# An exponential ahead of a copy in the attention rounds, and the w_out split rearranged

## Chip, cores and metric

The kernel runs on one core of one Trainium2 chip. The metric is device time in microseconds (us). The five engines of a core run their own instruction queues, each in program order, and meet through semaphores: TensorE (PE in the profile), VectorE (DVE), ScalarE (ACT), GpSimd (POOL) and SyncE (SP, which here only starts transfers).

## The reference, cut to what matters

One encoder layer for two groups of tokens, a prompt of 256 and a sample of 1024, width 1024, 8 attention heads of 64. The change touches the attention and the projection behind it:

```python
s = einsum('...qc,...kc->...qk', q, k) * HEAD_DIM ** -0.5 + bias   # windows of three dilations
p = exp(s - max(s)); den = sum(p)
o = einsum('...qk,...kc->...qc', p / den, v)      # branches merged by their denominators
mix = concatenate([attn, gmlp]) @ w_out           # (tokens, 1024) @ (1024, 1024)
x = layer_norm(alpha * x + mix)
```

Behind it follow the router, the top-k of 16 experts and the experts' matrices, which the change does not touch.

## The kernel before

**Stages.** A first stage (to about 315 us of the span) turns x, projects it and computes the gMLP half. Then the attention runs (315 to 517 us), then the w_out product with the first layer norm, tile by tile of 128 tokens, then the router, and from about 697 us the 16 experts.

**Two parts.** A float32 matrix is split into a high part (a rounding copy to fp32r) and a low part (whole minus high, `low(...)`, line 1316). Three products high*high, high*low and low*high replace one. w_out is held as 8 units of 128x1024, `wout[:, k, :]`, used in `W_ORDER` 4, 5, 6, 7, 0, 1, 2, 3. ACT makes high parts (`wout_high`, line 1123), DVE low parts (`wout_low`). The raw units lie at 43008 words, the parts in two blocks at 0 and 37888.

**Rounds.** The sample's attention is computed in 32 rounds R, four per head (r = R % 4), each for two tiles of 128 queries; the full 1024x1024 scores are formed and the mask is in the bias. In the round r = 1 the prompt's short tile of the head is scored as well. Work is a software pipeline over rounds, and each engine's order is written out by hand:

- PE in round R: `turn_inverse(R - 2)` (line 743, transposes the reciprocals of the denominators into PSUM bank 7); `scores(R)` (lines 701 and 707, in r = 1 also the short scores into bank 7, lines 721 and 722, which wait for `over_copy(R - 2)`); `values(R - 2)` (line 763, 32 matmuls that read both turned probability tiles of round R - 2 and so wait for both their copies); short values (774); then `turn_probs` of the two tiles of R - 1 (line 729, 8 transposes each; in r = 3 four more of the short tile go before them).
- ACT in round R: `over_copy(R - 2)` (line 1106, the turned reciprocals from bank 7 to SBUF), the exponential of tile 0 of R (line 1085), the copies of the two turned tiles of R - 1 from PSUM to SBUF (line 1076), the exponential of tile 1, in r = 1 the two short exponentials (1097).
- DVE in round R: bias and row minimum of the two score tiles (line 1391; two buffers `scored`, so a tile waits for the exponential two tiles back), reciprocals (1429, 1432), the scaling of the values (`attended`, line 1447), and splits of the next head's q and k (1422).

Six PSUM banks go round in pairs through the uses "scores" and "turned", each waiting for the use three places back.

**w_out before.** SP loads units 4 and 5 early, 6 and 7 and then 0 to 3 during the last head. ACT makes high 4 in round 28 and high 5 in round 30, and the other six behind the last `over_copy`. DVE makes low 4 in round 30, low 5 after `cat_low(0)` in the tail, and the other six behind the last `attended`. The product of the first token tile (`mix(0, 0)`, line 602) waits unit by unit for `s_ol`, the count of low parts; only DVE raises it.

Of the kernel before, what the change touches and what calls it, by code (L numbers as in the profile page):

```python
# [8 lines left out]
F32R = mybir.dt.float32r  # L9
# [7 lines left out]
D = 1024  # L17
KT = D // P
# [4 lines left out]
HEADS, HD = 8, 64  # L23
# [71 lines left out]
def build(nc, a, outs):  # L95
# [10 lines left out]
    with ExitStack() as ctx:  # L106
        def sem(name):
            return ctx.enter_context(nc.semaphore(name))

        psum = ctx.enter_context(nc.psum_tensor("banks", [P, 8, 512], F32))  # L110
        HI, LO = 0, 1

        def place(name, start, *shape, dt=F32):


            with ExitStack() as alone:
                if start:
                    alone.enter_context(nc.sbuf_tensor(name + "_below", [P, start], F32))
                return alone.enter_context(nc.sbuf_tensor(name, [P, *shape], dt))[(slice(None),) * (1 + len(shape))]
# [43 lines left out]
        lpart = place("logit_parts", 27904, P)  # L163
        addup = place("sum_of_four", 28032, EXPERTS)
        x_again = place("x_again", 16384, 2, D)
        wout_front = place("wout_parts_front", 0, 8, D, dt=F32R)
        wout_back = place("wout_parts_back", 37888, 8, D, dt=F32R)
        catT = place("catT_parts", 28672, 2, 2, KT, P, dt=F32R)
        ax1 = place("ax1", 8192, 2, D)
        resid = place("resid", 10240, 2, D)  # L170
# [72 lines left out]
        s_turned, s_turned_p = sem("inverse_turned"), sem("inverse_turned_short")  # L243
        s_over, s_over_p = sem("inverse_copied"), sem("inverse_copied_short")
        s_pt, s_ptc, s_pv, s_att = sem("probsT_done"), sem("probsT_copied"), sem("pv_done"), sem("att_out")
        s_wout_gm = sem("wout_gm_in")
        s_wout, s_ln1, s_xa = sem("wout_in"), sem("ln1_in"), [sem(f"x_again{i}") for i in range(2)]
        s_sh, s_sl = [sem(f"first_head_high{i}") for i in range(2)], [sem(f"first_head_low{i}") for i in range(2)]
        s_kq, s_rest = sem("qk_high"), sem("qk_rest")
# [70 lines left out]
        def tile_no(R, i):  # L320

            h, r = divmod(R, PAIRS)
            return PER_HEAD * h + 2 * r + i + (r > SHORT_ROUND)
# [22 lines left out]
        def short_scored_in(R):  # L346
            return 0 <= R < ROUNDS and R % PAIRS == SHORT_ROUND
# [37 lines left out]
        def parts_col(token):  # L385
            return (token - L_PROMPT) % TOKENS

        W_ORDER = [4, 5, 6, 7, 0, 1, 2, 3]
        W_HOME = {(HI, 4): (wout_front, 0), (HI, 5): (wout_front, 1), (LO, 4): (wout_front, 2), (LO, 5): (wout_front, 3),
                  (HI, 6): (wout_front, 4), (HI, 7): (wout_front, 5), (HI, 0): (wout_front, 6), (HI, 1): (wout_front, 7),  # L390
                  (LO, 6): (wout_back, 0), (LO, 7): (wout_back, 1), (LO, 0): (wout_back, 2), (LO, 1): (wout_back, 3),
                  (HI, 2): (wout_back, 4), (LO, 2): (wout_back, 5), (HI, 3): (wout_back, 6), (LO, 3): (wout_back, 7)}

        def w_out_part(part, k):
            block, i = W_HOME[part, k]
            return block[:, i, :]

        HIGH_STEPS = [(what, piece) for piece in (1, 0) for what in ("k", "q")]

# [55 lines left out]
        def _(sp):  # L455
# [81 lines left out]
                    sp.dma_start(wout[:, 4:6, :], w_rows[:, 4:6, :]).then_inc(s_wout_gm, 16)  # L537
            for piece in range(2):

                sp.wait_ge(s_dup[1][piece], PARTS_IN[piece] * (HEADS // 2))  # L540
            sp.dma_start(wout[:, 6:8, :], w_rows[:, 6:8, :]).then_inc(s_wout, 16)
            sp.dma_start(wout[:, 0:4, :], w_rows[:, 0:4, :]).then_inc(s_wout, 16)
            sp.wait_ge(s_pv, len(value_groups))
            load_x(0)
# [37 lines left out]
        def _(pe):  # L582
# [195 lines left out]
            for R in range(ROUNDS):  # L778
                if short_scored_in(R - 3):
                    turn_short_inverse((R - 3) // PAIRS)  # L780
                if R >= 2:
                    turn_inverse(R - 2)
                scores(R)
                if R == 0:
                    pe.wait_ge(s_free["act"], freed_in_all["act"])
                if R >= 2:
                    values(R - 2)
                if short_scored_in(R - 3):
                    short_values((R - 3) // PAIRS)
                if short_scored_in(R - 2):  # L790
                    turn_probs(short_no((R - 2) // PAIRS), PT * PT)
                if R >= 1:
                    turn_probs(tile_no(R - 1, 0), KT)
                    turn_probs(tile_no(R - 1, 1), KT)
# [205 lines left out]
        def _(act):  # L1000
# [69 lines left out]
            def probs_copy(n, blocks):  # L1070
                act.wait_ge(s_pt, n + 1)
                if n >= 4:
                    act.wait_ge(s_pv, group_of[n - 4] + 1)
                b = bank_pair["turned", n]
                src = psum[:, b:b + 2, :].rearrange("p b (k c) -> p (b k) c", c=P)[:, 0:blocks, :]
                nc.scalar.copy(probsT[n % 4][:, 0:blocks, :], src).then_inc(s_ptc, 1)

            def exponent(n):
                act.wait_ge(s_scored, n + 1)
                if n >= 4:  # L1080
                    act.wait_ge(s_pt, n - 3)
                if round_of(n) >= 2:
                    act.wait_ge(s_inv, round_of(n) - 1)
                col = n % 4 * 2
                nc.scalar.activation(probs[n % 4][:, :], scored[:, n % 2, :], ACT.Exp, bias=nmx[:, col:col + 1],  # L1085
                                     scale=-1.0, accum_out=den[:, den_cols(n):den_cols(n) + 1]).then_inc(s_probs, 1)
# [32 lines left out]
                nc.scalar.copy(catT[:, HI, t % 2, 4:8], gmT[:, :, tokens])  # L1119
                nc.scalar.copy(catT[:, HI, t % 2, 0:4], attT[:, :, tokens]).then_inc(s_ch, 1)  # L1120

            def wout_high(k):
                nc.scalar.copy(w_out_part(HI, k), wout[:, k, :]).then_inc(s_oh, 1)

            act.wait_ge(s_free["act"], sum(e == "act" for _, _, e in jobs))
# [3 lines left out]
            for R in range(ROUNDS + 1):  # L1129
                if R == ROUNDS - 1:  # L1130
                    act.wait_ge(s_att, taken_out[group_of[tile_no(ROUNDS - PAIRS, 0)]] + 2)
                    cat_copy(0)
                if short_scored_in(R - 3):
                    over_short_copy((R - 3) // PAIRS)
                if R >= 2:
                    over_copy(R - 2)
                if R < ROUNDS:
                    exponent(tile_no(R, 0))
                if short_scored_in(R - 2):
                    probs_copy(short_no((R - 2) // PAIRS), PT * PT)  # L1140
                if R == ROUNDS - 1:
                    exponent(tile_no(R, 1))
                if R >= 1:
                    probs_copy(tile_no(R - 1, 0), KT)
                    probs_copy(tile_no(R - 1, 1), KT)
                if R < ROUNDS - 1:
                    exponent(tile_no(R, 1))
                if short_scored_in(R):
                    short_exponents(R // PAIRS)
                if R == ROUNDS - PAIRS:  # L1150
                    act.wait_ge(s_wout_gm, 16)
                    act.wait_ge(s_qk, (PAIRS + 1) * (HEADS - 1))
                    wout_high(4)
                if R == ROUNDS - 2:
                    wout_high(5)

            over_copy(ROUNDS - 1)
            act.wait_ge(s_wout, 32)
            act.wait_ge(s_scored, PER_HEAD * HEADS)
            for k in W_ORDER[2:]:  # L1160
                if k == 2:
                    act.wait_ge(s_pv, len(value_groups))
                if k == 3:
                    act.wait_ge(s_ol, W_ORDER.index(1) + 1)
                wout_high(k)
            act.wait_ge(s_att, 2 * len(value_groups))
            for t in range(TILES + 2):
                if t >= 2:
# [122 lines left out]
        def _(dve):  # L1291
            chain = [0]

            def link(ins):

                chain[0] += 1
                ins.then_inc(s_dch, 1)
                dve.wait_ge(s_dch, chain[0])
# [154 lines left out]
                low(catT[:, LO, t % 2, 4:8], gmT[:, :, tokens], catT[:, HI, t % 2, 4:8])  # L1453
                low(catT[:, LO, t % 2, 0:4], attT[:, :, tokens], catT[:, HI, t % 2, 0:4]).then_inc(s_catTc, 1)

            def wout_low(k):
                dve.wait_ge(s_oh, W_ORDER.index(k) + 1)
                low(w_out_part(LO, k), wout[:, k, :], w_out_part(HI, k)).then_inc(s_ol, 1)

            def long_attended(R):  # L1460
# [14 lines left out]
            for R in range(ROUNDS):  # L1475
                add_bias(R, 0)
                add_bias(R, 1)
                if R >= 1:
                    invert(R - 1)
                if short_scored_in(R):  # L1480
                    add_short_bias(R // PAIRS)
                if short_scored_in(R - 3):
                    dve.wait_ge(s_pv, group_of[short_no((R - 3) // PAIRS)] + 1)
                if R >= 2:
                    long_attended(R - 2)
                if short_scored_in(R - 3):
                    short_attended((R - 3) // PAIRS)
                if short_scored_in(R - 1):
                    invert_short((R - 1) // PAIRS)
                if R // PAIRS + 1 < HEADS:  # L1490
                    for step in HIGH_AT.get(R % PAIRS, ()):
                        split_high(R // PAIRS + 1, step)
                if R == ROUNDS - 2:
                    wout_low(4)
            invert(ROUNDS - 1)
            short_attended(HEADS - 1)
            cat_low(0)
            wout_low(5)
            long_attended(ROUNDS - 2)
            long_attended(ROUNDS - 1)  # L1500

# [49 lines left out]
                dst = aff_a[32 * half:32 * half + EXPERTS, col * P:(col + 1) * P]  # L1551
                nc.vector.tensor_copy(dst, psum[0:EXPERTS, 1, 0:P]).then_inc(s_affTc, 1)

            for k in W_ORDER[2:]:
                if k == 2:
                    dve.wait_ge(s_ol, W_ORDER.index(0) + 1)
                if k == 3:
                    dve.wait_ge(s_ol, W_ORDER.index(2) + 1)
                wout_low(k)
            dve.wait_ge(s_ln1, 48)  # L1560

            link(nc.vector.tensor_tensor(addup, ident[:, 0:EXPERTS], ident[:, 32:32 + EXPERTS], ALU.add))
# [308 lines left out]
```

## Time and profile before

| | us |
|---|---|
| median of 3 runs | 2726.04 |
| lowest, highest | 2723.38, 2728.36 |
| the profiled execution | 2723.64 |
| its span | 2721.8 |
| PE busy in the span | 2634.6 |
| DVE busy | 1797.0 |
| ACT busy | 1549.6 |

The span runs from the first to the last instruction. A line of the timeline gives start, duration, engine, source line, operation, tiles and count of a merged group, and in brackets how long the engine was idle before it and what ended that. An overlap of an instruction with the one before by about 0.1 us is its pipeline, so from start to start a copy takes less than its own duration.

### The profile page before, as it was taken

To read this page: it belongs to the slowest core of one execution; us is meant where nothing else is said; L and a number is where in the kernel's file an instruction comes from. 1 tells how busy PE (TensorE), PEld (TensorE's weight loads), DVE (VectorE), ACT (ScalarE), POOL (GpSimd) and SP (SyncE) were. 2 spreads that over 40 slices of the span, in tenths; PEclk is the share of its full clock that TensorE was granted. 3 is DMA by queue.
4 is the path that set the end of the run, shared out by engine and by line. 5 is a ranking of instruction groups with operands and counts; after the bars stand their busy time and mean duration, and the time that the engine had idled before them with its cause. 6 is when DMAs were issued, how large, how long until landed. Compare 5 with 4: busy or idle time off the path is not lost.

```text
span 2721.8 us, 49717 instructions
## 1 busy us (share of the span) xinstructions
PE 2634.6 (97%) x20698; PEld 2064.4 (76%) x20698; DVE 1797.0 (66%) x2183; ACT 1549.6 (57%) x2001; POOL 227.5 (8%) x217
## 2 busy tenths in 40 slices
PE   8999999995899999999999999999999999999997
PEld 8898777784677777777777777777777777777765
DVE  4331366657777677667766776776676767767788
ACT  3102477621666666666656666666666666666663
POOL 0100132000000000000000010000000000000044
PEclk9999999997899999999999999999999999999998
DMA  5000234233678788878768797888788687878895
GB/s 187 32 32 21 76 91 115 92 124 147 237 283 306 274 285 299 305 270 318 275 253 305 283 315 268 284 300 297 276 320 281 257 293 282 313 272 285 298 338 213
DMA packets 299003, 646.50 MB, mean 238 GB/s; under 512 B 22899, under 2 KB 72499, under 8 KB 298739
## 3 DMA queue, kind: packets, MB, share of 16 engines
q1 hardware_dynamic: 288124, 610.95, 62.2%
q0 software_dynamic: 9024, 26.87, 3.6%
q10 hardware_dynamic: 1632, 5.51, 0.5%
q8 instruction: 164, 2.69, 0.4%
q14 instruction: 59, 0.48, 0.0%
HBM read 607.34 MB, written 26.28 MB: 233 GB/s over the span
## 4 chain that ended last, share of the span: by engine, by line
PE 93%; DVE 4%; issue 1%; ACT 1%; DMA 0%; POOL 0%; ACTq 0%; SPq 0%; DVEq 0%; POOLq 0%
PE banks L956 17%; PE banks L602 14%; PE banks L913 12%; PE banks L914 12%; PE banks L915 12%; PE banks L932 11%; PE banks L969 5%; PE banks L763 2%; PE banks L729 2%; DVE w_parts L1316 2%; PE banks L944 1%; PE banks L701 1%; PE banks L707 1%; PE banks L883 0%; ACT probs L1085 0%
## 5 line engine op out<-in xcount | busy, mean ns | idle before, releaser
L1316 DVE TENSOR_TENSOR w_parts<-raw_units,w_parts 128x1024 fp32r<-128x1024 f32 x1056 | 1272.7, 1227 | 445.2 <-ACT w_parts L1260 409.3
L1260 ACT CAST w_parts<-raw_units 128x1024 fp32r<-128x1024 f32 x1056 | 1106.2, 1056 | 538.1 <-PE banks L915 255.2
L913 PE MATMUL banks<-w_parts,xs_parts 128*128 128x512 f32 x1408 | 562.2, 399 | 4.4 <-DVE w_parts L1316 4.1
L914 PE MATMUL banks<-w_parts,xs_parts 128*128 128x512 f32 x1408 | 550.0, 391 | 0.0
L915 PE MATMUL banks<-w_parts,xs_parts 128*128 128x512 f32 x1408 | 549.8, 390 | 0.0
L956 PE MATMUL banks<-w_parts,h_parts 128*128 128x512 f32 x2112 | 498.3, 393 | 0.8 <-DVE w_parts L1316 0.8
L956 PEld LDWEIGHTS banks<-w_parts,h_parts 128*128 128x128 f32 x2112 | 391.4, 188 | 90.9 <-issue 10.0
L913 PEld LDWEIGHTS banks<-w_parts,xs_parts 128*128 128x128 f32 x1408 | 264.8, 188 | 82.7 <-issue 25.9
L932 PE MATMUL banks<-raw_units,xs_short 128*32 128x256 f32 (+1 forms) x6144 | 317.5, 362 | 0.0
L915 PEld LDWEIGHTS banks<-w_parts,xs_parts 128*128 128x128 f32 x1408 | 264.7, 188 | 56.8
L914 PEld LDWEIGHTS banks<-w_parts,xs_parts 128*128 128x128 f32 x1408 | 265.0, 188 | 51.2
L932 PEld LDWEIGHTS banks<-raw_units,xs_short 128*32 128x32 f32 x6144 | 188.4, 110 | 124.2 <-issue 22.5
L1805 POOL DMA_INDIRECT acc_rows<-ys,idx x15 | 31.2, 2077 | 1687.8 <-ACT ys_prompt L1242 1687.8
L602 PE MATMUL banks<-x_parts,win_parts 128*128 128x512 f32 (+1 forms) x864 | 165.7, 354 | 0.0
L602 PEld LDWEIGHTS banks<-x_parts,win_parts 128*128 128x128 f32 x864 | 142.8, 189 | 22.7
L969 PE MATMUL banks<-raw_units,h_short 128*32 128x256 f32 x2816 | 158.6, 380 | 0.0
L969 PEld LDWEIGHTS banks<-raw_units,h_short 128*32 128x32 f32 x2816 | 88.2, 110 | 63.5 <-issue 8.5
L1215 ACT ACTIVATE silu_gate_short<-banks 128x128 f32<-128x128 f32 x96 | 22.3, 267 | 191.7 <-PE banks L932 191.7
L1391 DVE CUSTOM_DVE_ANT_0 scored<-banks,relT 128x1024 f32<-128x1024 f32 (+1 forms) x80 | 81.9, 1061 | 57.2 <-PE banks L707 36.1
L602 PE MATMUL banks<-win_parts,x_parts 128*128 128x256 f32 x960 | 117.5, 284 | 0.0
L602 PEld LDWEIGHTS banks<-win_parts,x_parts 128*128 128x128 f32 x960 | 115.7, 192 | 0.2 <-issue 0.2
L1658 DVE TENSOR_TENSOR hidden_short<-silu_gate_short,banks 128x128 f32<-128x128 f32 x96 | 23.6, 274 | 118.5 <-ACT silu_gate_short L1215 118.5
(216 smaller groups left out, 2080.2 us busy)
## 6 DMA issues: line engine op xcount, KB each, us to landing
raw_units<-in_w_gate SPq DMA_DIRECT2D x352, 512.0 KB, 8.9
raw_units<-in_w_up SPq DMA_DIRECT2D x352, 512.0 KB, 9.6
raw_units<-in_w_down SPq DMA_DIRECT2D x352, 512.0 KB, 8.0
win_raw<-in_w_in SPq DMA_DIRECT2D x10, 1024.0 KB, 5.3
relT<-rel_bias SPq DMA_DIRECT2D x8, 960.0 KB, 4.6
x_rows<-x SPq DMA_DIRECT2D x10, 512.0 KB, 2.6
acc_rows<-ax SPq DMA_DIRECT2D x10, 512.0 KB, 2.8
fin<-acc_rows POOLq DMA_DIRECT2D x10, 512.0 KB, 7.3
```

The costliest lines, as they stand in the source:

```text
L602: last = nc.tensor.matmul(out, w_of(wp), x_of(xp), start=first and n == 0, stop=last_one and n == 2)
L729: last = nc.tensor.transpose(psum[:, b + k // 4, k % 4 * P:(k % 4 + 1) * P], probs[n % 4][:, k * P:(k + 1) * P], ident)
L763: last = nc.tensor.matmul(psum[HD * i:HD * i + HD, bank, 0:P], v_rows[:, S_TILE + k, h * HD:(h + 1) * HD], probsT[tiles[i] % 4][:, k, :], ...
L913: nc.tensor.matmul(out, xs_parts[:, HI, k, :], w_hi, start=k == 0, stop=False)
L914: nc.tensor.matmul(out, xs_parts[:, LO, k, :], w_hi, start=False, stop=False)
L915: last = nc.tensor.matmul(out, xs_parts[:, HI, k, :], w_lo, start=False, stop=k == KT - 1)
L932: last = nc.tensor.matmul(psum[32 * g:32 * g + 32, short_bank(e, c), 0:n // 2].rearrange("p (j f) -> p j f", j=2), xs_short[:, k, e % 4 * ...
L956: last = nc.tensor.matmul(psum[:, pair(e, NC)[half], :], h_parts[:, h_part, f, :], w_parts[:, w_part, slot, half * 512:half * 512 + 512], ...
L969: last = nc.tensor.matmul(psum[32 * g:32 * g + 32, short_bank(e, NC), 0:QUARTER], h_short[:, f, :], raw[:, (e * UNITS + GU_UNITS + f) % RI ...
L1260: nc.scalar.copy(w_parts[:, HI, n % SPLIT, :], raw[:, n % RING, :]).then_inc(s_hi, 1)
L1316: return nc.vector.tensor_tensor(out, whole, high.bitcast(F32), ALU.subtract)
L1391: return nc.vector.tensor_tensor_reduce(out=scored[:, n % 2, cols], in0=src, in1=relT[h % 2][:, lo:hi + 1][:, ::-1], scale=1.0, scalar=3e3 ...
```

## The change

The second exponential of a round goes ahead of the second copy on ACT. On PE the turn of the reciprocals goes behind the scores in rounds r = 2. The high parts of w_out get one block at 0, the low parts are written over the raw rows. Units 5 and 7 have both parts made by DVE, the other six high parts are ACT's. Four units are split during the last head (4, 5 and 6 in rounds 28 to 31 and 7 in the tail), and four (0 to 3) behind them. SP's loads of units 6 and 7 and of 0 to 3 get a semaphore each.

```diff
-        wout_front = place("wout_parts_front", 0, 8, D, dt=F32R)
-        wout_back = place("wout_parts_back", 37888, 8, D, dt=F32R)
+        wout_high = place("wout_high", 0, KT, D, dt=F32R)
+        wout_low = place("wout_low", 43008, KT, D, dt=F32R)
...
+        HIGH_BY_DVE = (5, 7)
+        HIGH_BY_ACT = [k for k in W_ORDER if k not in HIGH_BY_DVE]
...
+                sp.wait_ge(s_dup[0][piece], PARTS_IN[piece] * (HEADS // 2 - 1))
                 sp.wait_ge(s_dup[1][piece], PARTS_IN[piece] * (HEADS // 2))
-            sp.dma_start(wout[:, 6:8, :], w_rows[:, 6:8, :]).then_inc(s_wout, 16)
+            sp.dma_start(wout[:, 6:8, :], w_rows[:, 6:8, :]).then_inc(s_wout_gm2, 16)
...
-                if R >= 2:
+                if R >= 2 and not short_scored_in(R - 1):
                     turn_inverse(R - 2)
                 scores(R)
+                if R >= 2 and short_scored_in(R - 1):
+                    turn_inverse(R - 2)
...
                     probs_copy(tile_no(R - 1, 0), KT)
-                    probs_copy(tile_no(R - 1, 1), KT)
                 if R < ROUNDS - 1:
                     exponent(tile_no(R, 1))
+                if R >= 1:
+                    probs_copy(tile_no(R - 1, 1), KT)
...
                 if R == ROUNDS - 2:
-                    wout_high(5)
-
+                    act.wait_ge(s_wout_gm2, 16)
+                    split_wout_high(6)
+
+            act.wait_ge(s_wout, 16)
+            act.wait_ge(s_scored, PER_HEAD * HEADS)
+            for k in (0, 1):
+                split_wout_high(k)
             over_copy(ROUNDS - 1)
-            act.wait_ge(s_wout, 32)
-            act.wait_ge(s_scored, PER_HEAD * HEADS)
-            for k in W_ORDER[2:]:
...
+            for k in (2, 3):
+                split_wout_high(k)
...
+            def split_wout(k):
+                if k in HIGH_BY_DVE:
+                    link(nc.vector.tensor_copy(w_out_part(HI, k), wout[:, k, :]))
+                else:
+                    dve.wait_ge(s_oh, HIGH_BY_ACT.index(k) + 1)
                 low(w_out_part(LO, k), wout[:, k, :], w_out_part(HI, k)).then_inc(s_ol, 1)
...
+                if R == ROUNDS - 3:
+                    split_wout(4)
                 if R == ROUNDS - 2:
-                    wout_low(4)
+                    dve.wait_ge(s_wout_gm, 16)
+                    dve.wait_ge(s_qk, (PAIRS + 1) * (HEADS - 1))
+                    split_wout(5)
+                if R == ROUNDS - 1:
+                    split_wout(6)
             invert(ROUNDS - 1)
             short_attended(HEADS - 1)
             cat_low(0)
-            wout_low(5)
+            dve.wait_ge(s_wout_gm2, 16)
+            split_wout(7)
             long_attended(ROUNDS - 2)
             long_attended(ROUNDS - 1)
...
-            for k in W_ORDER[2:]:
...
-                wout_low(k)
+            for k in W_ORDER[4:]:
+                split_wout(k)
```

## Rows read from the trace of the kernel before

**Rows 1.** Stretches: length, busy (instructions) of PE, PEld, DVE, ACT, POOL; granted clock.
```profile
325.00:515.00 190.00, 182.17 (x1891) 149.76 (x1891) 124.28 (x333) 152.91 (x268) 46.63 (x66) 1.00 0.38 104
515.00:526.00 11.00, 9.57 (x62) 6.00 (x58) 9.44 (x15) 7.10 (x9) 0.00 (x0) 1.00 0.27 96
650.00:700.00 50.00, 11.61 (x59) 8.75 (x59) 44.07 (x115) 11.65 (x18) 4.80 (x5) 0.56 0.52 180
```

**Rows 2.** Waits in 325 to 515 us: total, times, longest.
```profile
PE banks L721 <- ACT over_den L1106: 6.7, 7, 1.8
```

**Rows 3.** Timeline of PE, rounds 20 (r = 0) to 24 (r = 0).
```profile
438.77 1.97 PE L729 MATMUL banks<-ident,probs 128*128 128x128 f32 x16
...
443.27 0.36 PE L721 MATMUL banks<-k_high,q_parts 128*128 128x256 f32 x1 [0.82 <-ACT over_den L1106]
...
445.81 1.97 PE L729 MATMUL banks<-ident,probs 128*128 128x128 f32 x16
...
449.41 1.97 PE L763 MATMUL banks<-probsT,v_rows 128*64 128x128 f32 x32
451.31 1.97 PE L729 MATMUL banks<-ident,probs 128*128 128x128 f32 x16
...
454.93 1.97 PE L763 MATMUL banks<-probsT,v_rows 128*64 128x128 f32 x32
456.83 2.40 PE L729 MATMUL banks<-ident,probs 128*128 128x128 f32 x20
...
460.96 1.97 PE L763 MATMUL banks<-probsT,v_rows 128*64 128x128 f32 x32
```

**Rows 4.** Timeline of ACT beside it.
```profile
439.90 1.93 ACT L1076 COPY probsT<-banks 128x1024 f32<-128x1024 f32 x2 [0.84 <-PE banks L729]
441.72 1.16 ACT L1085 ACTIVATE probs<-scored,nmx 128x1024 f32<-128x1024 f32 x1
...
442.86 0.26 ACT L1106 COPY over_den<-banks 128x128 f32<-128x128 f32 x1
...
446.94 1.93 ACT L1076 COPY probsT<-banks 128x1024 f32<-128x1024 f32 x2 [1.94 <-PE banks L729]
...
458.40 1.93 ACT L1076 COPY probsT<-banks 128x1024 f32<-128x1024 f32 x2 [0.29 <-PE banks L729]
```

**Rows 5.** Timeline of the third round (R = 2), ACT and PE.
```profile
323.61 1.90 ACT L1076 COPY probsT<-banks 128x1024 f32<-128x1024 f32 x2
...
324.96 0.30 PE L743 MATMUL banks<-ident,inv_den 128*128 128x128 f32 x1 [1.33 <-DVE nmx L1391]
```

**Rows 6.** Round 30 and the tail: ACT.
```profile
502.56 1.91 ACT L1076 COPY probsT<-banks 128x1024 f32<-128x1024 f32 x2
...
512.50 1.97 ACT L1076 COPY probsT<-banks 128x1024 f32<-128x1024 f32 x2
```

**Rows 7.** Round 30, tail and first product tile: PE.
```profile
501.31 1.97 PE L729 MATMUL banks<-ident,probs 128*128 128x128 f32 x16
...
517.32 1.67 PE L602 MATMUL banks<-wout_parts_front,catT_parts 128*128 128x512 f32 x6
...
526.05 1.77 PE L602 MATMUL banks<-wout_parts_front,catT_parts 128*128 128x512 f32 x7
```

**Rows 8.** DVE: a copy to fp32r (head 5), then the tail.
```profile
446.63 0.69 DVE L1422 CAST q_parts<-qT_last 64x1024 fp32r<-64x1024 f32 x1
...
514.37 1.22 DVE L1316 TENSOR_TENSOR wout_parts_front<-wout_raw,wout_parts_front 128x1024 fp32r<-128x1024 f32 x1
515.62 0.61 DVE L1447 TENSOR_TENSOR attT<-banks,over_den 64x128 f32<-64x128 f32 x2
517.51 0.61 DVE L1447 TENSOR_TENSOR attT<-banks,over_den 64x128 f32<-64x128 f32 x2 [1.28 <-PE banks L763]
518.15 4.63 DVE L1316 TENSOR_TENSOR wout_parts_back<-wout_raw,wout_parts_front 128x1024 fp32r<-128x1024 f32 x4
522.70 2.50 DVE L1316 TENSOR_TENSOR wout_parts_back<-wout_raw,wout_parts_back 128x1024 fp32r<-128x1024 f32 x2
```

More of the change, by code:

```diff
@@ L245, in build @@
         s_pt, s_ptc, s_pv, s_att = sem("probsT_done"), sem("probsT_copied"), sem("pv_done"), sem("att_out")
-        s_wout_gm = sem("wout_gm_in")
+        s_wout_gm, s_wout_gm2 = sem("wout_gm_in"), sem("wout_gm_rest_in")
         s_wout, s_ln1, s_xa = sem("wout_in"), sem("ln1_in"), [sem(f"x_again{i}") for i in range(2)]
@@ L388, in build @@
         W_ORDER = [4, 5, 6, 7, 0, 1, 2, 3]
[L389 to L392, printed above, removed]
+        HIGH_BY_DVE = (5, 7)
+        HIGH_BY_ACT = [k for k in W_ORDER if k not in HIGH_BY_DVE]
         def w_out_part(part, k):
-            block, i = W_HOME[part, k]
-            return block[:, i, :]
+            return wout_high[:, W_ORDER.index(k), :] if part == HI else wout_low[:, k, :]
         HIGH_STEPS = [(what, piece) for piece in (1, 0) for what in ("k", "q")]
@@ L1120, in cat_copy, with split_wout_high @@
                 nc.scalar.copy(catT[:, HI, t % 2, 0:4], attT[:, :, tokens]).then_inc(s_ch, 1)
-            def wout_high(k):
+            def split_wout_high(k):
                 nc.scalar.copy(w_out_part(HI, k), wout[:, k, :]).then_inc(s_oh, 1)
@@ L1152, in _ @@
                     act.wait_ge(s_qk, (PAIRS + 1) * (HEADS - 1))
-                    wout_high(4)
+                    split_wout_high(4)
                 if R == ROUNDS - 2:
-                    wout_high(5)
-            over_copy(ROUNDS - 1)
-            act.wait_ge(s_wout, 32)
-            act.wait_ge(s_scored, PER_HEAD * HEADS)
-            for k in W_ORDER[2:]:
[L1161 to L1165, printed above, removed]
+                    act.wait_ge(s_wout_gm2, 16)
[4 more added lines that the diff above has]
+                split_wout_high(k)
+            over_copy(ROUNDS - 1)
+            for k in (2, 3):
+                split_wout_high(k)
             act.wait_ge(s_att, 2 * len(value_groups))
@@ L1454, in cat_low @@
                 low(catT[:, LO, t % 2, 0:4], attT[:, :, tokens], catT[:, HI, t % 2, 0:4]).then_inc(s_catTc, 1)
-            def wout_low(k):
-                dve.wait_ge(s_oh, W_ORDER.index(k) + 1)
+            def split_wout(k):
[3 more added lines that the diff above has]
+                    dve.wait_ge(s_oh, HIGH_BY_ACT.index(k) + 1)
                 low(w_out_part(LO, k), wout[:, k, :], w_out_part(HI, k)).then_inc(s_ol, 1)
@@ L1552, in aff_copy @@
                 nc.vector.tensor_copy(dst, psum[0:EXPERTS, 1, 0:P]).then_inc(s_affTc, 1)
-            for k in W_ORDER[2:]:
[L1555 to L1558, printed above, removed]
-                wout_low(k)
+            for k in W_ORDER[4:]:
+                split_wout(k)
             dve.wait_ge(s_ln1, 48)
```

## The prediction

> **What bounds the kernel now.** I read the stretches first. Through the attention PE is busy 182.17 of 190 us at a granted clock of 1.00, that is 2.4 GHz, while DVE and ACT have slack on average (124.28 and 152.91 us) [rows 1]. So a change to ACT's order can win at most PE's idle time, and costs whatever new idle time it puts into PE's queue. The list of waits says where PE's idle time is: in front of line 721, the short scores of round r = 1, seven times for 6.7 us, always for `over_copy` [rows 2]. The timelines of PE and of ACT over one head, laid side by side, give the distances that decide this change [rows 3, 4]. The last view is the tail: there the product of the first tile (line 602) stands still between its units for DVE's low parts, since its first half should take about 24 matmuls of 0.23 us (1.77 us for 7, the last drawn out), 5.5 us, and takes 526.05 - 517.32 = 8.7 us [rows 7].
>
> I count time in a round from t, the start of PE's turns (line 729). The periods are 445.81 - 438.77 = 7.04 (r = 0 to 1), 5.50 (to 2), 5.52 (to 3) us, and the head's whole is 24.5 us.
>
> **The second exponential ahead of the second copy.** `values(R)` reads both turned tiles, so PE's line 763 of the next round waits for the second copy. Before, ACT's first copy starts at t + 1.13 (438.77 to 439.90, 445.81 to 446.94), two copies take 441.72 - 439.90 = 1.82, that is 0.91 each to the next start and 1.93 - 0.91 = 1.02 to the end. The second copy is thus over at t + 3.06. PE comes to the values at t + 3.60 (445.81 to 449.41), t + 3.62 (451.31 to 454.93) and, where the four short turns and the short inverse are in the round, t + 4.13 (456.83 to 460.96). The margin is only about 0.4 to 0.5 us once a semaphore's way is taken off, which I read from `over_copy` to line 721: 443.27 - (442.86 + 0.26) = 0.15 us.
>
> The exponential put in between takes 442.86 - 441.72 = 1.14 us from start to start [rows 4], and its scores are long there, as the exponential follows the copies without an idle bracket. So the second copy lets PE go at t + 1.13 + 0.91 + 1.14 + 1.02 + 0.15 = t + 4.35. New waits in front of the values: 0.75 us in r = 2, 0.73 in r = 3. In the round with the short turns the first copy starts at t + 1.57 (456.83 to 458.40), PE is let go at t + 4.79, and the wait in the following r = 0 is 0.66. In r = 1 nothing is added: PE is at line 721 only at t + 4.50 because of `over_copy`, which stands behind both pieces of work in either order, at the same time. So the old wait of 0.82 us stays and the new ones come beside it. PE has nothing to fill them with, since its queue goes in order, and everything behind (turns, copies, next scores) moves along.
>
> Where it counts: R = 3 (0.73) and R = 4 (0.66), then r = 2, 3, 0 of six heads (R = 6 to 28), 6 x 2.14 = 12.8 us; together 14.2. In rounds 30 and 31 the path goes over to ACT, which works without a gap to the tail. There only the start of the work counts: PE's turns of round 30 come 0.75 late, so the first copy starts at t + 0.75 + 1.13 = 503.19 instead of 502.56 [rows 6, 7], 0.63 us. Sum 14.9 us. Bounds: if a copy released PE with no delay at all 0.15 x 20 = 3 us less; if PE's first weight load adds another 0.15, 3 more.
>
> **The turn of the reciprocals behind the scores in r = 2.** Eight instructions change place; the only wait in front of one is 1.33 us in R = 2 [rows 5]. It goes, but the values of that round are then held by the second copy: 323.61 + 0.91 + 1.14 + 1.02 + 0.15 = 326.83. Before, they came 1.8 us (3.60 less the 1.8 of sixteen turns) behind 324.96, at 326.8. What was won is late again by the copy: 0, at best 0.1, at worst 0.1. In the other seven I take 0: it reaches ACT's `over_copy` later than before by 1.8 us, but that stands behind the short exponentials.
>
> **w_out during the last head.** DVE gets low 4 one round earlier, high and low 5 in round 30, low 6 in 31, about 0.69 + 1.22 + 1.22 us more inside the rounds than before. DVE is 65% busy there [rows 1] and waits for PE's scores, which now come later still; I take 0, and 3.1 us if none of it were covered. The instructions queued behind are the biases and, through them, ACT's exponentials and PE's turns. ACT has one high part in round 28 and one in round 30 as before: 0. The loads go in the same order to the same queue; the added waits are for transfers long done: 0.
>
> **The tail.** Units 4, 5 and 6 are ready. At 514.37, where low 5 stood, DVE makes high and low 7 [rows 8]. No row shows a high part on DVE. The nearest is the cast of 64x1024 at 0.69 us, with as many elements in each partition; the upper end is the 1.22 of a low part. I take 0.69. `attended(30)` then starts at 516.3 instead of 515.62, `over_copy(31)` is through near 517.4, and `attended(31)` still starts at 517.51, as it waits for PE's values until then. ACT's high 0 and 1 fit between its last copies (end 514.5 [rows 6]) and `over_copy`: two of about 1 us. With 1.22 the margin of 0.1 us is gone and 0.4 us comes on top. Behind it DVE has four low parts instead of six: starts 1.14 us apart (4.63 for 4, less 1.22, over 3), the last ends at 518.15 + 3 x 1.14 + 1.22 = 522.79, where it was 522.70 + 2.50 = 525.20. The second half of the tile's product follows that end by 0.85 before (526.05), so it moves to 523.6: 2.4 us won, 2.0 with the dear copy; up to 3.2 if the product ran unbroken. ACT's high 2 and 3 are done by 519.2 and bind nothing. The layer norms and experts behind follow.
>
> **Sum.** 14.9 - 2.4 = +12.5 us on the profiled 2723.64, which is the span of 2721.8 and 1.8 around it: 2736.1. The median of the runs lies 2.4 us above the profiled execution: **2738.5**.
>
> **Rivals.**
>
> *The exponential's lead opens the short scores.* The mechanism would be that tile 1's scores buffer comes free 0.9 us earlier, DVE and ACT run ahead, `over_copy` is early, and PE's 6.7 us at line 721 go. For it: those waits are real, and ACT itself idles 0.84 and 1.94 us before the copies. Against: this idle time is for PE's turns, and stands ahead of the copies in either order. It decides from the point where the second copy is free within 0.45 us of the old time, against 1.14 inserted. Then -6.7 - 2.4: about 2717, faster.
>
> *The delay is absorbed.* If the values began on the first tile, or PE's queue hid 1.14 us, only the tail is left: 2726.0 - 2.4 = 2723.6, within what a measurement tells from no change. The shared wait for both copies speaks against it.
>
> *The splits uncover themselves.* DVE's work in rounds 29 to 31 delays biases, and the tail's win is eaten: +14.9 to +18, 2741 to 2744. The order of magnitude of DVE's slack speaks against it.
>
> *The clock falls.* With stops every round PE is busy 182/(190 + 14), 89%. Row evidence: at 87% (515 to 526) the granted clock is 1.00; it is 0.56 in 650 to 700, where PE works 11.61 of 50 us [rows 1]. Were the lower level (1.2 GHz) granted for one head, its 23 us of PE work would double: 2762 or more. The Trainium skill, "TensorE: Matmul & The Clock Gate", section "A second HAM failure mode: psum-queue depth-cycling", says that micro-idle gaps between groups of matmuls can make the clock swing between its levels; by that rule this change would be much dearer than my sum. The 0.82 us stops of the kernel before did not do it.
>
> **Chances.** My forecast 0.80, with an own range of 2733 to 2743 (3 us either way from the release, some from the splits and the runs' spread of 5 us); opened short scores 0.06; absorbed 0.08; uncovered splits 0.04; clock 0.02. A measurement of this kernel tells about 0.2%, 5.5 us, from no change, so "same" is 2720.6 to 2731.5. Faster 0.06, same 0.08, slower 0.86. For the range I take 2731 to 2744, which leaves out the faster cases and the clock.
>
> **What would show it.** In the profile after: line 763 has an idle bracket for line 1076 of 0.6 to 0.9 us in about 20 rounds, 14 us in the list of waits; line 721 still waits 6 to 7 us for `over_copy`; a head takes 26.7 us instead of 24.5; the first product starts near 532 and its second half follows 6.3 instead of 8.7 us later. I am wrong if line 763 waits for nothing, if line 721's wait shrinks, or if the biases on DVE start late in rounds 30 and 31.

## The result, and the profile after

The changed kernel takes 2736.97 us, the kernel before 2727.09 us in the same series of six executions each: ratio 1.0042, 95% interval 1.0031 to 1.0054, slower by 8 to 15 us. A second series gave 1.0041 (1.0028 to 1.0055). One of the six executions of the changed kernel (4474.57 us at a mean granted clock of 0.556) and one of the eleven of e7 below (3744.51 us at 0.666) are slow executions, which the medians include and the ratios leave out. The forecast was +12.5 us and 2738.5 us. The medians lie 9.9 us apart, the ratio makes 11.5 us of the median before, and in the profiled executions (2723.64 and 2737.18 us) the spans are 2721.8 and 2735.4 us, 13.6 apart; the stages below are read from these two.

The timeline of PE, rounds 20 to 24, answers to [rows 3]:

```profile
448.07 1.97 PE L727 MATMUL banks<-ident,probs 128*128 128x128 f32 x16
...
452.57 0.36 PE L719 MATMUL banks<-k_high,q_parts 128*128 128x256 f32 x1 [0.82 <-ACT over_den L1106]
...
455.11 1.97 PE L727 MATMUL banks<-ident,probs 128*128 128x128 f32 x16
...
459.39 1.97 PE L761 MATMUL banks<-probsT,v_rows 128*64 128x128 f32 x32 [0.45 <-ACT probsT L1076]
461.29 1.97 PE L727 MATMUL banks<-ident,probs 128*128 128x128 f32 x16
...
465.57 1.97 PE L761 MATMUL banks<-probsT,v_rows 128*64 128x128 f32 x32 [0.61 <-ACT probsT L1076]
467.47 2.40 PE L727 MATMUL banks<-ident,probs 128*128 128x128 f32 x20
...
472.19 1.97 PE L761 MATMUL banks<-probsT,v_rows 128*64 128x128 f32 x32 [0.51 <-ACT probsT L1076]
```

The values (now line 761) wait for the copies in r = 2, 3 and 0, and line 719 (the short scores) has its old 0.82 us beside them. The periods are 7.04, 6.18, 6.18 and 7.05 us where they were 7.04, 5.50, 5.52 and 6.47. ACT in round 21, the counterpart of [rows 4]:

```profile
456.24 1.01 ACT L1076 COPY probsT<-banks 128x1024 f32<-128x1024 f32 x1 [1.94 <-PE banks L727]
457.15 1.16 ACT L1085 ACTIVATE probs<-scored,nmx 128x1024 f32<-128x1024 f32 x1
...
458.29 1.00 ACT L1076 COPY probsT<-banks 128x1024 f32<-128x1024 f32 x1
```

The second copy starts at t + 3.18 and ends at t + 4.18; PE goes at 459.39, t + 4.28. The list of waits from 325 to 535 us gives for each pair the total, the times and the longest. The prediction had named 14 us in front of line 761; PE itself (line 761 on PE) has 12.0, its weight loads (PEld) 19.4:

```profile
PEld banks L761 <- ACT probsT L1076: 19.4, 23, 1.0
...
PE banks L761 <- ACT probsT L1076: 12.0, 23, 0.6
...
PE banks L719 <- ACT over_den L1106: 6.7, 7, 1.8
```

The tail, DVE, against [rows 8]:

```profile
518.45 0.69 DVE L1458 CAST wout_high<-wout_raw 128x1024 fp32r<-128x1024 f32 x1
...
529.69 0.69 DVE L1458 CAST wout_high<-wout_raw 128x1024 fp32r<-128x1024 f32 x1
530.41 1.23 DVE L1316 TENSOR_TENSOR wout_low<-wout_raw,wout_high 128x1024 fp32r<-128x1024 f32 x1
531.67 0.61 DVE L1447 TENSOR_TENSOR attT<-banks,over_den 64x128 f32<-64x128 f32 x2
532.83 0.61 DVE L1447 TENSOR_TENSOR attT<-banks,over_den 64x128 f32<-64x128 f32 x2 [0.55 <-PE banks L761]
533.48 4.63 DVE L1316 TENSOR_TENSOR wout_low<-wout_raw,wout_high 128x1024 fp32r<-128x1024 f32 x4
```

DVE's high part takes 0.69 us, and `attended(31)` still waits for PE, so the added work costs nothing there. Four low parts remain behind it instead of six. In e6, which has this edit alone, round 29 to the product's start takes 21.52 us against 21.51 before. The product's start and the wait that is left in it, on PE, against [rows 7]:

```profile
532.65 0.50 PE L600 MATMUL banks<-wout_high,catT_parts 128*128 128x512 f32 x1
...
538.16 0.50 PE L600 MATMUL banks<-wout_high,catT_parts 128*128 128x512 f32 x1 [0.17 <-DVE wout_low L1316]
```

**One thing was not in the sum.** Round 28 to 29 takes 9.57 us, where it took 7.99. PE there:

```profile
506.42 0.43 PE L719 MATMUL banks<-k_high,q_parts 128*128 128x256 f32 x1 [1.77 <-ACT over_den L1106]
...
507.42 3.20 PE L761 MATMUL banks<-probsT,v_rows 128*64 128x128 f32 x32
```

The same 32 matmuls took 1.97 us elsewhere. The stretches of one us (length; busy of PE, PEld, DVE, ACT, POOL; granted clock) say why:

```profile
506.00:507.00 1.00, 0.58 (x3) 0.61 (x4) 1.00 (x3) 1.00 (x3) 0.00 (x0) 0.78 0.00 0
507.00:508.00 1.00, 1.00 (x9) 0.78 (x9) 0.82 (x7) 0.41 (x2) 0.00 (x0) 0.50 0.00 0
...
509.00:510.00 1.00, 1.00 (x12) 1.00 (x10) 0.00 (x0) 0.00 (x0) 0.00 (x0) 0.51 0.00 0
510.00:511.00 1.00, 1.00 (x16) 0.83 (x13) 0.27 (x1) 0.00 (x0) 0.00 (x0) 1.00 0.00 0
```

Behind a wait of 1.77 us the granted clock stands at 0.50 (1.2 GHz) until about 510, and the round loses 9.57 - 7.99 = 1.58 us. The wait is the one of the other heads, 0.82 us, made 0.95 us longer by ACT's high part of unit 4 at the end of round 28, ahead of `over_copy`; it stands in the kernel before too (e5 moves that part).

The table divides all the 13.6 us, from the starts of PE's turns and of the first layer norm (line 1509 before, 1519 after):

| part | before | after | difference | forecast |
|---|---|---|---|---|
| start of the span to first turns | 321.25 | 321.63 | +0.4 | 0 |
| first turns to those of round 1 -> 2 | 7.43 | 7.39 | 0.0 | 0 |
| to the turns of round 28 | 159.14 | 171.96 | +12.8 | +14.2 |
| round 28 to 29 | 7.99 | 9.57 | +1.6 | 0 |
| round 29 to the product's start | 21.51 | 22.10 | +0.6 | +0.6 |
| product's start to the layer norm | 14.40 | 12.01 | -2.4 | -2.4 |
| the rest of the kernel | 2190.1 | 2190.7 | +0.6 | 0 |

### The profile page after: what moved, and what is told of

Read it like the earlier page. It is cut to its first block, busy times and chain, and to the rows that moved or that the text cites. A ratio compares the mean times of both kernels' runs of the same rounds, so it can differ in the third digit from the quotient of the medians.

```text
span 2735.4 us, 49717 instructions
## 1 busy us (share of the span) xinstructions
PE 2638.8 (96%) x20698; PEld 2067.9 (76%) x20698; DVE 1800.2 (66%) x2185; ACT 1543.9 (56%) x1999; POOL 226.5 (8%) x217
## 4 chain that ended last, share of the span: by engine, by line
PE 91%; DVE 4%; issue 2%; ACT 2%; DMA 0%; POOL 0%; ACTq 0%; SPq 0%; DVEq 0%; POOLq 0%
PE banks L956 17%; PE banks L600 14%; PE banks L913 12%; PE banks L914 12%; PE banks L915 12%; PE banks L932 11%; PE banks L969 5%; PE banks L761 2%; PE banks L727 2%; DVE w_parts L1316 2%; PE banks L944 1%; ACT probsT L1076 1%; ACT probs L1085 0%; PE banks L883 0%; PE banks L608 0%
## 5 line engine op out<-in xcount | busy, mean ns | idle before, releaser
L600 PE MATMUL banks<-wout_high,catT_parts 128*128 128x512 f32 x320 | 107.0, 401 | 0.2 <-DVE wout_low L1316 0.2
```

What stands on the lines that cost most here:

```text
L600: last = nc.tensor.matmul(out, w_of(wp), x_of(xp), start=first and n == 0, stop=last_one and n == 2)
```

## The experiments

Each is compared with the kernel before, run beside it; a ratio below 1 is faster. "To 28" is the time from PE's second group of turns to those of round 28, in the profiled execution; "29 to product" is from the turns of round 29 to the product's start, "rest" from the first layer norm to the end. The spans are of one execution each, so an edit is read from the stages and, over all executions, from the median and the ratio.

| run | median, us | before, us | ratio (95%) | span | to 28 | 28 to 29 | 29 to product | rest |
|---|---|---|---|---|---|---|---|---|
| before | | | | 2721.8 | 159.14 | 7.99 | 21.51 | 2190.1 |
| changed | 2736.97 | 2727.09 | 1.0042 (1.0031-1.0054) | 2735.4 | 171.96 | 9.57 | 22.10 | 2190.7 |
| e1 | 2724.01 | 2724.49 | 1.0004 (0.9995-1.0013) | 2722.2 | 160.02 | 9.02 | 22.17 | 2190.6 |
| e2 | 2739.54 | 2724.49 | 1.0051 (1.0037-1.0065) | 2740.2 | 171.93 | 9.56 | 22.09 | 2193.1 |
| e3 | 2726.30 | 2724.49 | 1.0005 (0.9996-1.0014) | 2726.4 | 159.18 | 7.98 | 21.51 | 2190.3 |
| e4 | 2732.24 | 2724.49 | 1.0027 (1.0016-1.0038) | 2726.9 | 167.20 | 7.05 | 21.64 | 2190.2 |
| e5 | 2736.99 | 2724.76 | 1.0045 (1.0031-1.0058) | 2731.7 | 171.96 | 7.04 | 22.09 | 2190.2 |
| e6 | 2724.00 | 2724.76 | 0.9996 (0.9987-1.0005) | 2722.3 | 159.12 | 7.98 | 21.52 | 2192.7 |
| e7 | 2720.68 | 2724.76 | 0.9981 (0.9972-0.9990) | 2722.3 | 154.66 | 7.04 | 21.52 | 2191.6 |
| e8 | 2717.20 | 2724.76 | 0.9974 (0.9963-0.9985) | 2713.3 | 154.69 | 6.27 | 21.45 | 2190.4 |
| e9 | 2736.65 | 2725.72 | 1.0041 (1.0028-1.0055) | 2733.5 | 171.92 | 7.97 | 22.09 | 2191.3 |
| e10 | 2717.00 | 2725.72 | 0.9969 (0.9959-0.9978) | 2712.9 | 154.63 | 6.28 | 21.51 | 2190.3 |

**e1, the exponential put back.** The changed kernel, but

```diff
                     probs_copy(tile_no(R - 1, 0), KT)
-                if R < ROUNDS - 1:
-                    exponent(tile_no(R, 1))
-                if R >= 1:
                     probs_copy(tile_no(R - 1, 1), KT)
+                if R < ROUNDS - 1:
+                    exponent(tile_no(R, 1))
```

> The changed kernel with one part undone: on ACT both copies come before the second exponential again; the turn behind the scores and the rearranged w_out stay. Theory (the second copy, 1.14 us later, holds PE's values in three rounds of four): all of the 14.9 us go, line 761 waits for the copies for under 1 us in total, a head takes 24.5 us, line 719 still waits 6.7 us; the tail keeps its 2.4 us and round 2 wins 0.6 to 0.8 more, since its scores go earlier and no copy holds its values. Span about 3 us under the kernel before, 2718 to 2720. Rival (the w_out splits or the moved turn cost a part of it): the span stays 3 us or more above that, and line 761 or DVE's biases in rounds 29 to 31 wait.

The waits of line 761 for copies are down to one, 0.9 us of the weight load, the new 12 us are gone, and the product's start to the layer norm is 11.98 us: both as expected. The span is not 3 us lower. Two things stand against it. Behind the wait of 1.77 us there is again a spell of the lower clock, which costs 1.04 us in round 28 to 29 (9.02 us) and 0.59 us in the next (6.26 instead of 5.67); round 1 has one too (0.50 from 322 to 324 us). And r = 1 to 2 takes 5.67 instead of 5.50 us, in six heads. PE there:

```profile
446.10 1.97 PE L727 MATMUL banks<-ident,probs 128*128 128x128 f32 x16
447.82 1.19 PE L699 MATMUL banks<-k_high,q_parts 128*128 128x512 f32 x4
...
449.61 0.33 PE L741 MATMUL banks<-ident,inv_den 128*128 128x128 f32 x1
449.87 1.97 PE L761 MATMUL banks<-probsT,v_rows 128*64 128x128 f32 x32
```

The turn of the reciprocals takes 0.26 us to the next start behind the scores. In its old place, among transposes, the next start followed by 0.03 (in the kernel before from 447.61 to 447.64), but the scores came 1.83 us behind the start of the turns where they now come 1.72 behind it, so it cost 0.11 there. Its move is a cost of its own, 0.17 us in a round, which the late copy hid in the changed kernel: r = 1 to 2 takes 6.18 us there and in e2, with the turn in its old place.

**e2, the exponential alone.** The kernel before with the second exponential ahead of the second copy, as in the changed kernel, and nothing else.

> The kernel before with nothing but the second exponential ahead of the second copy. Theory: +14.9 us on the span (about 2736.7), less at most 0.8 if the tail differs, with 20 to 23 waits of 0.55 to 0.75 us in front of the values. Rival (part of the cost comes from the other edits): clearly less than +13 us.

```profile
PE banks L763 <- ACT probsT L1076: 12.8, 22, 0.6
```

To round 28 it takes 171.93 us, as long as the changed kernel to 0.03. This one order carries the whole slowdown; the median lies 15.1 us above the kernel before, without the tail's gain. The profiled span, 18.4 us above, holds 3.0 us behind the first layer norm's start, where nothing was edited.

**e3, the exponential between the copies in rounds r = 0 alone.** In the kernel before, `probs_copy(0)`, `exponent(1)`, `probs_copy(1)` for `R % PAIRS == 0`, the old order in the others.

> The kernel before with the second exponential between the copies in rounds r = 0 alone (8 of 32). Theory: the copies of such a round are read in round r = 1, where PE is held by the turned reciprocals until t + 4.50 and reaches the values behind the short scores, later than the late copy at t + 4.35: no cost, span within 0.5 us of the kernel before, line 721 waits the same 6.7 us. Rival (each insertion costs about 0.65 us whatever the round, for instance through ACT's order itself): +5 us. Rival (the lead of the exponential opens the short scores): line 721's wait shrinks.

To round 28: 159.18 us, 0.04 more than before, and line 721 waits 6.8 us. So the same insertion costs 0.58 to 0.68 us where PE reads the copy at once and nothing where PE is held by something else. The profiled span, 4.6 us more, was not within the 0.5 expected, but the turns begin 4.96 us later, ahead of every affected round:

```profile
52.00:60.00 8.00, 8.00 (x33) 5.92 (x32) 4.08 (x4) 1.94 (x3) 0.00 (x0) 0.57 0.23 58
310.00:322.00 12.00, 10.80 (x71) 9.08 (x69) 5.48 (x9) 7.49 (x11) 0.00 (x0) 1.00 0.21 69
322.00:330.00 8.00, 7.11 (x29) 5.72 (x30) 6.76 (x16) 5.02 (x8) 3.27 (x5) 0.57 0.73 192
```

There is a spell of the lower clock at 52 to 60 us, in code that is the same in both kernels, and one in 322 to 330; in the profile of the kernel before both stretches stand at 1.00.

**e4, the exponential ahead of both copies in every round.** The changed kernel with `exponent(tile_no(R, 1))` above the first `probs_copy`.

> The changed kernel with the second exponential ahead of both copies in every round. Theory: the copies stay together, so the values wait for almost nothing, and over_copy comes 0.9 us earlier in r = 1, which removes about 0.8 us of each wait at line 719. But in rounds 2, 3 and 0 ACT has no idle time that holds a whole exponential, the first copy comes 0.2 to 0.7 us later, and the second score tile (line 699) waits for its bank. Sum against the changed kernel -10 to -14 us, against the kernel before -3 to +3 us. Rival of the prediction (an early exponential frees everything): -6.7 and -3, about 10 us under the kernel before.

```profile
PEld banks L699 <- ACT probsT L1076: 19.5, 30, 1.3
...
PE banks L699 <- ACT probsT L1076: 9.2, 16, 0.8
...
PE banks L719 <- ACT over_den L1106: 0.7, 1, 0.7
```

The kinds of wait are the expected ones: none at the values, 0.7 instead of 6.7 us at the short scores, and new ones of the second score tile (line 699) for the first copy. The size was missed: r = 2 to 3 takes 6.59 us, 1.07 over the kernel before, where the first copy was expected at most 0.7 us late; r = 3 to 0 takes 7.04, 0.57 over. The median is 7.7 us and the profiled span 5.1 us over the kernel before, not within 3. Against the changed kernel it wins 4.8 us to round 28 and 7.8 from the first turns to the layer norm, where 10 to 14 were expected.

**e5, high 4 moved.** The changed kernel, but (the two waits ahead of each call, which move with it, are left out)

```diff
+                if R == ROUNDS - 3:          # behind over_copy(R - 2)
+                    split_wout_high(4)
...
-                if R == ROUNDS - PAIRS:      # end of round 28
-                    split_wout_high(4)
```

> The changed kernel with ACT's high part of unit 4 made in round 29 behind over_copy, where ACT idles, instead of at the end of round 28, where it stands ahead of over_copy. Theory: the one wait of 1.77 us at the short scores of round 29 is followed by about 3.4 us at a granted clock of 0.50, which costs 1.6 us. Without the high part the wait is 0.82 us as in the other heads, and the clock stays at 1.00: round 28 to 29 takes 7.04 instead of 9.57 us, span 2.5 us less. Rival (the clock falls because of the many new waits of the change, wherever they add up): the spell comes all the same, 0.95 us less only.

Round 28 to 29 takes 7.04 us at a clock of 1.00, 2.53 less than the changed kernel's, as expected: the wait is back to 0.83 us. Of the 2.53 only 0.95 are shown to be this edit's, since e9 below, with the long wait, has no spell either. Five executions lie between 2733.5 and 2738.7 us, and their ratio (1.0045) does not show the 2.5: this profile has its spell at 320 to 326 us instead.

**e6, w_out alone.** The kernel before with the new blocks, loads and splits only.

> The kernel before with nothing but the rearranged w_out (no exponential, no turn moved). Theory: the attention runs as before, 5.50, 5.52, 6.47, 7.03 us a round, and the tail wins 2.2 to 2.4 us, unless a spell of the lower clock comes behind the wait of round 29 (then 1 to 1.8 us are given back). Against the first experiment, rounds r = 1 to 2 take 5.50 instead of 5.67: the moved turn of the reciprocals costs 0.17 us in each. Rival (the rearrangement costs inside rounds 29 to 31): those rounds get longer than 7.99, 5.50, 5.52.

Rounds 28 to 31 are 7.98, 5.50 and 5.52 us, so DVE's added work inside them costs nothing, and the stretch from the product's start to the layer norm is 11.96 instead of 14.40 us: the tail's 2.4 us are this edit's. Between the medians only 0.8 us of it shows (0.9996, 0.9987 to 1.0005), too little to tell.

**e7, the exponential ahead of both copies in r = 0 alone.** The kernel before, with `exponent(1)` above the copies where `R % PAIRS == 0`.

> The kernel before with the second exponential ahead of both copies in rounds r = 0 alone, w_out as before. Theory: over_copy comes about 0.9 us earlier, the wait at line 721 goes from 0.82 to nearly 0 in six heads and is about 0.9 shorter in the last, the first copy is at most 0.2 us late; seven rounds of 6.3 instead of 7.03 us: span 5 us less. Rival (what is won at line 721 is late again in the next round, at the values or at the biases): rounds r = 1 to 2 grow by as much, span unchanged.

r = 0 to 1 takes 6.28 instead of 7.03 us, the others are unchanged (5.50, 5.52, 6.47), and round 28 to 29 takes 7.04. PE's waits at the short scores are down from 6.7 us to one, in round 29:

```profile
PE banks L721 <- ACT over_den L1106: 0.7, 1, 0.7
```

Together 4.5 + 0.95 us. The median is 4.1 us lower (ratio 0.9981, 0.9972 to 0.9990). The profiled span (2722.3) does not show it: as in e3, this profile has the lower clock at 52 to 60 and in 322 to 330 us (0.57 in both), and the first turns begin 4.98 us later than in the kernel before's.

**e8 and e10, versions from the findings.** w_out as changed, the turn in its old place, high 4 as in e5, and the lead as in e7; e8 has the lead in r = 1 too. ACT's order against the kernel before, in short form:

```diff
-                if R >= 1:
-                    probs_copy(tile_no(R - 1, 0), KT)
-                    probs_copy(tile_no(R - 1, 1), KT)
-                if R < ROUNDS - 1:
-                    exponent(tile_no(R, 1))
+                if R < ROUNDS - 1 and R % PAIRS == 0:      # e8: in (0, 1)
+                    exponent(tile_no(R, 1))
+                if R >= 1:
+                    probs_copy(tile_no(R - 1, 0), KT)
+                    probs_copy(tile_no(R - 1, 1), KT)
+                if R < ROUNDS - 1 and R % PAIRS != 0:      # e8: not in (0, 1)
+                    exponent(tile_no(R, 1))
```

> A version built from the findings: the rearranged w_out, the turn in its old place, the second exponential ahead of both copies in rounds r = 0 and 1 (where ACT has 0.84 and 1.94 us of idle time ahead of them) and behind both in r = 2 and 3, high 4 in round 29 behind over_copy. Theory: seven rounds of 6.3 us, round 29 too, and the tail's 2.3: 5.5 + 0.9 + 2.3 = 8 to 9 us under the kernel before, no lower clock in the attention. Rival: r = 1 has no room for the exponential once PE comes 0.8 us earlier; then the second score tile of r = 2 waits for the first copy, 0.2 to 0.5 us in each head, and only 5 us are left.

> The version built from the findings with the second exponential ahead of both copies in rounds r = 0 alone, behind both in the other three. Theory: the lead in r = 1 moves nothing on PE, since ACT's first copy there waits for PE's turns; the rounds are those of the seventh experiment (5.50, 5.52, 6.47, 6.28), round 29 takes 6.3, the median lies 8 us under the kernel before. Rival (the lead in r = 1 is what frees DVE in r = 2): rounds r = 2 get 0.1 us or more longer than in the version with both.

Both have seven rounds of 6.3 us, the one from 28 to 29 included, at a full clock in 440 to 500 us with PE busy all 60 us of it (e10):

```profile
440.00:500.00 60.00, 60.00 (x634) 49.04 (x628) 42.38 (x113) 50.41 (x88) 11.75 (x17) 1.00 0.38 112
```

ACT shows where the room was: the exponential now stands in what was idle time in front of the first copy (0.84 us in [rows 4]), and `over_copy` starts 3.14 us after the turns (435.20) instead of 4.09:

```profile
435.40 1.15 ACT L1083 ACTIVATE probs<-scored,nmx 128x1024 f32<-128x1024 f32 x1
...
436.54 1.91 ACT L1074 COPY probsT<-banks 128x1024 f32<-128x1024 f32 x2
438.34 0.27 ACT L1104 COPY over_den<-banks 128x128 f32<-128x128 f32 x1
```

The lead in r = 1 brings nothing (154.69 and 154.63 us to round 28). e10 takes 2717.0 us, 8.7 less than the kernel before (0.9969, 0.9959 to 0.9978), and 19.7 less than the changed one in e9's series.

**e9, the changed kernel again.**

> The changed kernel once more, to see in a second profile whether the wait of 1.77 us at the short scores of round 29 is followed by the lower clock each time. Theory: the wait makes a spell possible and does not fix it: the spell costs 1.6 us in round 29 or is absent there, and the rest of the table of rounds is the same to 0.02 us (6.18, 6.18, 7.05, 7.04). Rival (the spell belongs to the changed kernel's round 29): again 9.57 us.

Round 28 to 29 takes 7.97 us, with the same wait of 1.77 in front, and the clock is full:

```profile
505.00:513.00 8.00, 7.01 (x73) 5.64 (x75) 5.33 (x15) 5.33 (x11) 0.00 (x0) 1.00 0.00 0
```

All other rounds from R = 2 on repeat to 0.02 us. So the spell is not a property of the changed kernel: the wait was there in the kernel before too, without a spell in its profile. Of the seven profiles with this wait three have a spell behind it, of the five without it (e4, e5, e7, e8, e10) none; these are too few to tell whether taking the wait away prevents the spell.

## Why the prediction was right

**The second copy.** Right in mechanism and place. The values wait in r = 2, 3 and 0, nothing is added in r = 1, line 719 keeps 6.7 us. e2 shows that this order alone costs 12.8 us to round 28, e3 that the wait for the copy is the cause and not ACT's order as such, and e1 that the cost goes when the order goes. The size was a little too large: 0.68, 0.66 and 0.58 us a round against 0.75, 0.73 and 0.66. The mis-sized term is the semaphore's way, taken as 0.15 us from `over_copy` to the short scores; from the end of the copy (458.29 + 1.00) to the values it was 0.10, and the copy lasts 1.00, not 1.02. Over 20 rounds that is 1.4 us.

**The round that goes over to ACT.** 0.59 against 0.63 us.

**The turn behind the scores.** Taken as 0. In the changed kernel it was 0 (6.18 us for r = 1 to 2, as in e2), since the copy came later still; e1 shows that it costs 0.17 us in each r = 2 once that cover is gone. I had the wait it might remove in view and not its own place on PE.

**w_out.** The rounds' cost 0 (e6), DVE's high part 0.69, the tail 2.39 against 2.4 us.

**The clock.** I gave it a rival's 0.02 with a price of 23 us. It came in a small form: 1.58 us in round 29 in one of the changed kernel's two profiles. The wait of 1.77 us in round 29 was in my rows only as "longest 1.8", and I argued from the stops of 0.82. The profiled span thus agrees with the forecast to 1.1 us partly because 1.4 us too much for the waits met 1.6 us for a spell that was not in it. In e9, without the spell in round 29, first turns to layer norm take 220.99 us, 10.5 more than before; of the 2.0 us to the forecast 1.4 are the waits' size and 0.4 lie in the first round.

The many small waits did not lower the clock. Over ten rounds of the changed kernel with PE busy 91% (columns as above):

```profile
440.00:500.00 60.00, 54.72 (x565) 44.73 (x563) 36.48 (x97) 44.54 (x78) 14.10 (x20) 1.00 0.39 114
```

The Trainium skill, "TensorE: Matmul & The Clock Gate", section "A second HAM failure mode: psum-queue depth-cycling", tells of a kernel whose frequent micro-idles between groups of matmuls made the clock swing between its two levels. This trace shows no such thing for waits of 0.43 to 0.84 us; the one spell in its rounds stands behind the single long wait.

**The rivals.** *Opened short scores:* not in this order; e7 shows that the wait does open when the exponential stands ahead of both copies, where ACT is idle. My objection, that the idle time stands ahead of the copies in either order, named the place where the gain was. *Absorbed* is refuted by the waits of line 761, *uncovered splits* by e6.

What stays open: executions of the same code differ by a few us, and what sets off a spell of the lower clock is not shown. The spells go with a part of these differences: 1.6 us in round 29, about 5 us ahead of the first turns in e3 and e7. Behind the first layer norm's start, later than every edit, the four profiles with a granted clock of 0.91 in 2620 to 2660 us (e2, e6, e7, e9) take 2191.3 to 2193.1 us and the eight with 0.96 there 2190.1 to 2190.7, and the 0.6 us between the kernel before and the changed one are the whole scatter of these eight. Each execution's mean granted clock points the same way: of the kernel before, run beside the experiments, the 17 executions at 0.989 have spans of 2721.6 to 2723.0 us, the 18 at 0.986 of 2722.9 to 2727.0. The profiled execution of the kernel before is one at 0.989, so the 13.6 us between the profiles are counted from near its lowest time.

## What to carry to other kernels

Before an instruction is put ahead of another on one engine, measure the slack of the one that is pushed back: here the reader of the second copy came 0.4 us behind it, and the exponential takes 1.14. The same instruction is free in the engine's idle time: ahead of both copies in the one round in four where ACT waited and PE was held behind ACT's queue, it removed 0.75 us a round. A tuned loop whose rounds differ should be ordered round by round; and a wait behind which everything else is hidden also hides what other edits cost.

## What the runs showed of the hardware

A single wait of PE of 1.77 us, in a stretch where it is otherwise busy, was followed by a granted clock of 0.50 in three profiles (changed, e2, and e1 from 1.4 us behind its end) and by 1.00 in four (before, e3, e6, e9); the waits of 0.82 us that recur in each head were followed by none in any profile. A wait of 2.09 us in round 1, the same in all kernels, has such a spell beside it in eight of the twelve profiles. A spell behind the 1.77 us cost 1.57 and 1.58 us in round 29 (e2, changed), and 1.04 us there and 0.59 us in the next round in e1.

A transpose of 128 columns between other transposes and the score matmuls puts the scores 0.11 us later (1.83 us behind the start of the turns against 1.72 without it), but takes 0.26 us from start to start between the scores and the values; the move costs 0.17 us a round.

From the end of ACT's copy to the start of PE's values that wait for it pass 0.10 us, from the end of the small `over_copy` to the short scores 0.15 us.
